# Seven block products for the down projection of a first feed-forward

## The diff under test

The down product becomes 7 parts of 11 steps (77 instead of 88), of the blocks of `w_down` and of the gated tensor or of sums of them. Parts 2, 4 and 6 accumulate onto the PSUM banks of parts 0, 2 and 4 and each is added into `XR` when it ends. The sums are made by GpSimd during the up product in 22 jobs, in one buffer `TW1`, with a store to new scratch tensors; the buffer lies where two of the 22 buffers of reloaded blocks are. GpSimd makes all low parts of reloaded blocks from the 23rd on, VectorE the 22 before. The up product's passes now accumulate products onto a PSUM bank after ScalarE has copied it, in place of VectorE's additions; for this two of the four token sums are negated, and the fifth and sixth product trade places.

```diff
-    SHAPE1 = [("X11", 0), ("X21", 1), ("T2", 5), ("T1", 4), ("X22", 6), ("T3", 2), ("T4", 3)]
+    SHAPE1 = [("X11", 0), ("X21", 1), ("T2", 5), ("T1", 4), ("T3", 2), ("X22", 6), ("T4", 3)]
+    DOWN1 = [(("a", 0, 0), ("b", 0, 1)), (("a", 1, 0), ("b", 1, 1)), (("s", 0), ("t", 2)), (("s", 3), ("t", 1)),
+             (("s", 1), ("t", 0)), (("s", 2), ("b", 1, 0)), (("a", 1, 1), ("t", 3))]
+    INTO1 = [((0, 1),), ((0, 1),), ((0, 0),), ((0, 0), (4, 0)), ((4, 0),), ((0, 0),), ((4, 1),)]
...
 # pe_ff1: an up pass, then the down product
-            out = self.s_bank(n, i)
+            out = self.f1_bank(n, (0, 2, 0, 1, 0, 1, 0)[i])
+            first, onto = i in (0, 1, 3), i not in (0, 1, 3)
...
-                elif i == 1:
-                    q.wait_ge(S.snp1, n)
-                else:
-                    q.wait_ge(S.ev1, 7 * (n - 1) + (1, 2, 3, 4, 6)[i - 2] if n else 0)
+                elif i == 2:
+                    q.wait_ge(S.snp1, 3 * n + 1)
+                elif i == 4:
+                    q.wait_ge(S.snp1, 3 * n + 2)
+                elif i == 5:
+                    q.wait_ge(S.snp1, 3 * n + 3)
+                elif i == 6:
+                    q.wait_ge(S.ev1, 3 * n + 2)
...
-        for w in range(88):
-            p, k = w // 22, w % 22
+        for w in range(7 * NK):
+            p, k = w // NK, w % NK
...
 # act_ff1: ScalarE's order in a pass
+        def taken_shared(n):
+            q.wait_ge(S.prd1, 7 * n + 3)
+            q.wait_ge(S.ev1, 3 * n)
+            q.act(self.u2[:, :], self.f1_bank(n, 0), ACT.Copy).then_inc(S.snp1)
...
             if n + 1 < NQ:
-                for b in (0, 5, 4, 2):
-                    high(n + 1, b)
+                high(n + 1, 0)
+                high(n + 1, 4)
+            taken_shared(n)
+            if n + 1 < NQ:
+                high(n + 1, 5)
...
+            taken_fifth(n)
...
 # dve_ff1: five of the additions after a product go
-        def shared(n):
-            q.wait_ge(S.prd1, 7 * n + 3)
-            q.tt(u2, p1, self.s_bank(n, 2), ALU.subtract).then_inc(S.ev1)
...
 # pool_ff1: the jobs
+        def weight_sums(j):
+            q.wait_ge(S.tl1, 4)
+            q.wait_ge(S.jd1, 32 * j)
+            q.dma(self.TW1[:, :, :], self.io["dn1"][2 * j:2 * j + 2, :, :, :].rearrange("i h p c -> p (i h) c")).then_inc(
+                S.jl1, 16)
+            a11, a21, a12, a22 = [self.TW1[:, x, :] for x in range(4)]
+            q.wait_ge(S.jl1, 48 * j + 16)
+            q.tt(a22, a21, a22, ALU.add).then_inc(S.jb1)
...
+            q.dma(self.io["s_s1"][j, :, :, :], self.TW1[:, :, :]).then_inc(S.jd1, 16)
...
+        def block_sums(j):
+            q.wait_ge(S.jd1, 32 * j + 16)
+            q.wait_ge(S.du1, 32 * j + 32)
...
-        for n in range(NQ):
-            added(n)
+        added(0)
+        for n in range(1, NQ):
+            added(n)
+            job(n - 1)
+        for x in range(NQ - 1, 2 * NK):
+            job(x)
+        q.wait_ge(S.dul1, 22)
+        for u in range(22, 7 * NK):
             u_low(u)
...
 # sp_ff1: u_load, the reload of a gated block
+            if u in (20, 21):
+                q.wait_ge(S.jd1, 32 * NK)
```

More of the change, by code:

```diff
@@ L381, in __init__ @@
         self.EU, self.EUR, self.EU_FREE = [], [], []
[L382 to L389, removed]
+        homes = [("g", k, 0, 1) for k in range(4)] + [("g", 4, 0, 2), ("g", 5, 0, 2), ("g", 4, 1, 6), ("g", 5, 1, 6)]
+        homes += [("a", k, 1, 7) for k in (0, 1, 2)] + [("a", 6, 1, 7), ("a", 7, 1, 7)]
+        homes += [("a", k, 1, 7) for k in (4, 5, 3)] + [("g", k, 1, 7) for k in range(4)]
         for which, k, half, free in homes:
@@ L395, in __init__ @@
             self.EU_FREE.append(free)
+        for x in range(2):
+            one = Area(nc, sq + 4096 * x, sq + 4096 * x + 4096)
+            self.EUR.append(Area(nc, one.lo + 2048, one.hi).get("eur", [P, 512])[:, :])
+            self.EU.append(tuple(one.get("eu", [P, 512], F32R)[:, :] for _ in range(2)))
+            self.EU_FREE.append(7)
+        self.TW1 = Area(nc, sq, sq + 8192).get("tw1", [P, 4, 512])
         w = Area(nc, lo + 4096, TOP)
@@ L1558, with f1_bank @@
     PAIRS1 = [(part, i) for i in range(PLAIN) for part in ("g", "v")]
-    SHAPE1 = [("X11", 0), ("X21", 1), ("T2", 5), ("T1", 4), ("X22", 6), ("T3", 2), ("T4", 3)]
-    E_FREE = {slot: max(w for w in range(88) if w % DW == slot) for slot in range(DW)}
+    SHAPE1 = [("X11", 0), ("X21", 1), ("T2", 5), ("T1", 4), ("T3", 2), ("X22", 6), ("T4", 3)]
+    def f1_bank(self, n, x):
+        return self.bank(4 * ((n + 1) % 2) + x)
+    DOWN1 = [(("a", 0, 0), ("b", 0, 1)), (("a", 1, 0), ("b", 1, 1)), (("s", 0), ("t", 2)), (("s", 3), ("t", 1)),
+             (("s", 1), ("t", 0)), (("s", 2), ("b", 1, 0)), (("a", 1, 1), ("t", 3))]
+    INTO1 = [((0, 1),), ((0, 1),), ((0, 0),), ((0, 0), (4, 0)), ((4, 0),), ((0, 0),), ((4, 1),)]
+    SQUARES1 = [(1, n) for n in range(4)] + [(0, n) for n in (4, 5, 6, 7, 0, 1, 2, 3)] + [(1, n) for n in range(4, 8)]
+    E_SLOT = [w % DW for w in range(74)] + [6, 7, 8]
+    E_FREE = {slot: max(w for w in range(77) if w < 74 and w % DW == slot or w == 68 + slot > 73) for slot in range(DW)}
     def f1_tile(self, x):
@@ L1588, in e_done, with squared1, added1, done1 @@
     def e_done(self, q, w):
-        p, k = w // 22, w % 22
-        if k < 21:
-            q.wait_ge(self.S.dk1, 21 * p + k + 1)
+        p, k = w // NK, w % NK
+        if k < NK - 1:
+            q.wait_ge(self.S.dk1, (NK - 1) * p + k + 1)
         else:
             q.wait_ge(self.S.dn1, 4 * p + 4)
+    def squared1(self, m):
+        t, n = self.SQUARES1[m]
+        return (self.S.ps if t else self.S.sF), len([x for x in self.SQUARES1[:m + 1] if x[0] == t])
+    def added1(self, m):
+        t, n = self.SQUARES1[m]
+        return (self.S.pa if t else self.S.aF), len([x for x in self.SQUARES1[:m + 1] if x[0] == t]) - 1
+    def done1(self, q, t, n):
+        q.wait_ge(self.S.fe1, 4 + n + 1 if t and n < 4 else 24 + n + 1 if t or n < 4 else 16 + n + 1)
+    def e_freed(self, q, p):
+        q.wait_ge(self.S.fe1, (4, 8, 12, 20, 24)[p])
     def e_sem(self, w):
         S = self.S
-        return (S.e0, S.e1, S.e2, S.e3, S.e4, S.e5, S.e6, S.e7, S.e8)[w % DW], 16 * (w // DW + 1)
+        slot = self.E_SLOT[w]
+        return (S.e0, S.e1, S.e2, S.e3, S.e4, S.e5, S.e6, S.e7, S.e8)[slot], 16 * self.E_SLOT[:w + 1].count(slot)
     def eu_sem(self, u):
@@ L1628, in part @@
                 xh, xl = self.sums1(name, k)
-                q.mm(out, h[:, ws], xh, k == 0, False)
-                q.mm(out, h[:, ws], xl, False, False)
-                t = q.mm(out, l[:, ws], xh, False, k == 3)
+                q.mm(out, h[:, ws], xh, first and k == 0, False, onto)
+                q.mm(out, h[:, ws], xl, False, False, onto)
+                t = q.mm(out, l[:, ws], xh, False, k == 3, onto)
             t.then_inc(S.prd1)
@@ L1636, in pe_ff1 @@
             for i in range(7):
[L1637 to L1640, removed]
-                elif i == 1:
-                    q.wait_ge(S.snp1, n)
-                else:
-                    q.wait_ge(S.ev1, 7 * (n - 1) + (1, 2, 3, 4, 6)[i - 2] if n else 0)
+                if i == 0:
+                    q.wait_ge(S.uev, 2 * (PLAIN + n - 1) if n else 0)
+                elif i == 2:
[6 more added lines that the diff above has]
+                    q.wait_ge(S.ev1, 3 * n + 2)
                 part(n, i)
-        for w in range(88):
-            p, k = w // 22, w % 22
+        for w in range(7 * NK):
+            p, k = w // NK, w % NK
             q.wait_ge(S.dwl1, w + 1)
[L1650 to L1654, removed]
+            q.wait_ge(S.dul1, w + 1)
+            if k == 0 and p < 2:
+                q.wait_ge(S.uev, 2 * (NFF - 1 + p))
+            elif k == 0:
+                self.e_freed(q, p - 2)
+            wh, wl = self.EWT[self.E_SLOT[w]]
+            uh, ul = self.EU[w % 22]
+            first, onto = k == 0 and p in (0, 1, 3, 5), p in (2, 4, 6)
             for n in range(4):
-                if w == 0:
-                    q.wait_ge(S.snp1, NQ)
-                    q.wait_ge(S.ev1, 7 * NQ - 6 if n < 3 else 7 * NQ)
                 out, ws = self.d_bank(p, n), slice(n * P, n * P + P)
[L1660 to L1663, removed]
+                q.mm(out, wh[:, ws], uh, first, False, onto)
+                q.mm(out, wh[:, ws], ul, False, False, onto)
+                t = q.mm(out, wl[:, ws], uh, False, k == NK - 1, onto)
+                if k == NK - 1:
                     t.then_inc(S.dn1)
-            if k < 21:
+            if k < NK - 1:
                 t.then_inc(S.dk1)
@@ L1742, in act_ff1 @@
         tap_value(1)
-        for b in (0, 5, 4, 2):
+        for b in (0, 4, 5, 2):
             high(0, b)
@@ L1747, in act_ff1 @@
         sums_high(3)
-        tap_value(2)
         for n in range(NQ):
+            i = PLAIN + n - 1
             if n:
-                tap_value(PLAIN + n - 1)
+                tap_gate(i)
+            tap_value(i)
             taken(n)
```

(203 more changed lines are left out.)

95 lines of the change are left out of this document (49 added, 46 removed), and 4 rows, old and new, of the table SHARED.

## What the kernel has to compute

```python
h2 = rms_norm(x, norm2_g)
up = h2 @ w_up                              # [1024, 1024] @ [1024, 2*2816]
up = causal_depthwise_conv(up, ffn_dw_w)    # width 3
gate, val = jnp.split(up, 2, axis=-1)
x = x + (jax.nn.silu(gate) * val) @ w_down  # [1024, 2816] @ [2816, 1024]
```

## Where the time went without the edit

| | |
|---|---|
| time, median of 3 runs | 2779.89 us (2778.55 to 2785.9) |
| profiled execution, own time | 2782.16 us |
| its span | 2780.5 us |
| TensorE busy | 2714.4 us (98%), 12219 matmuls |
| VectorE / ScalarE / GpSimd busy | 1758.4 / 1131.0 / 640.6 us |
| DMA | 414.45 MB, mean 149 GB/s |
| chain that ended last | TensorE 79%, VectorE 12%, ScalarE 4%, issue 3%, DMA 2%, GpSimd 1% |

### Profiler output for the unedited kernel

The page is one execution under the profiler, slowest core; times in us unless marked ns, Lnnn a source line. Parts: engine busy times, 40 slices in busy tenths (PEclk is TensorE's granted clock), DMA queues, the critical chain, the costliest instruction groups (busy, mean ns, idle before and its releaser), DMA issues.

```text
span 2780.5 us, 31459 instructions
## 1 busy us (share of the span) xinstructions
PE 2714.4 (98%) x12219; PEld 2197.0 (79%) x12219; DVE 1758.4 (63%) x2235; ACT 1131.0 (41%) x1590; POOL 640.6 (23%) x548
## 2 busy tenths in 40 slices
PE   9989999999999999999999999999999999999997
PEld 7877668788888788888878888766777888888886
DVE  6886554689999843243324444566548787776567
ACT  4423442343433443221235655665345322223543
POOL 1213111000110042010002222113423244444113
PEclk9999999999999999999999999999999999999999
DMA  3224532334444464344623232666543365657874
GB/s 123 84 83 140 145 80 103 140 104 122 130 121 121 157 234 138 117 150 157 214 84 102 69 99 85 173 183 189 195 169 125 137 213 188 204 189 248 262 251 133
DMA packets 147283, 414.45 MB, mean 149 GB/s; under 512 B 18616, under 2 KB 23352, under 8 KB 147136
## 3 DMA queue, kind: packets, MB, share of 16 engines
q1 hardware_dynamic: 115024, 309.97, 34.3%
q0 software_dynamic: 32112, 102.48, 11.9%
HBM read 309.46 MB, written 102.92 MB: 148 GB/s over the span
## 4 chain that ended last, share of the span: by engine, by line
PE 79%; DVE 12%; ACT 4%; issue 3%; DMA 2%; POOL 1%; SPq 0%; DVEq 0%; POOLq 0%; ACTq 0%
PE ps L218 77%; DVE cacc L189 3%; PE ps L221 2%; ACT PB L183 1%; POOL ga L186 1%; DVE cv L189 1%; DVE PB L189 1%; DVE tr L189 1%; DVE tl L186 0%; DVE YA L186 0%; DMA raw<-in_w_win 0%; DVE sqacc L186 0%; DVE ps L198 0%; DVE T L189 0%; DMA RBc<-scr_inv 0%
## 5 line engine op out<-in xcount | busy, mean ns | idle before, releaser
L218 PE MATMUL ps<-AH,wh 128*128 128x512 f32 (+1 forms) x1104 | 446.0, 404 | 19.4 <-DVE T L186 7.0
L218 PE MATMUL ps<-AH,wl 128*128 128x512 f32 (+1 forms) x1104 | 432.0, 391 | 0.0
L218 PE MATMUL ps<-AL,wh 128*128 128x512 f32 (+1 forms) x1104 | 431.6, 391 | 0.0
L218 PEld LDWEIGHTS ps<-AH,wh 128*128 128x128 f32 (+1 forms) x1104 | 206.6, 187 | 72.2 <-issue 10.4
L218 PE MATMUL ps<-stk,stk 128*128 128x512 f32 (+3 forms) x832 | 245.1, 409 | 12.8 <-DVE small L198 6.9
L218 PEld LDWEIGHTS ps<-AH,wl 128*128 128x128 f32 (+1 forms) x1104 | 206.5, 187 | 46.6
L218 PEld LDWEIGHTS ps<-AL,wh 128*128 128x128 f32 (+1 forms) x1104 | 207.0, 187 | 44.4 <-issue 2.9
L218 PEld LDWEIGHTS ps<-stk,stk 128*128 128x128 f32 x832 | 147.9, 191 | 83.2 <-issue 34.0
L186 DVE TENSOR_TENSOR wl<-raw,wh 128x1024 fp32r<-128x1024 f32 (+1 forms) x76 | 112.7, 1484 | 150.2 <-ACT wh L183 135.0
L218 PE MATMUL ps<-euh,ewt 128*128 128x512 f32 x640 | 198.8, 391 | 2.1 <-DVE eul L186 2.1
L186 POOL TENSOR_TENSOR wl<-raw,wh 128x1024 fp32r<-128x1024 f32 (+3 forms) x47 | 102.0, 2171 | 319.3 <-ACT wh L183 319.2
(11 more groups left out here) (324 smaller groups left out, 6373.6 us busy)
## 6 DMA issues: line engine op xcount, KB each, us to landing
ewr<-in_dn SPq DMA_DIRECT2D x88, 256.0 KB, 3.2
pwr<-in_w_up SPq DMA_DIRECT2D x38, 512.0 KB, 4.1
swr<-in_w_gu SPq DMA_DIRECT2D x38, 512.0 KB, 4.1
raw<-in_w_w2in SPq DMA_DIRECT2D x32, 512.0 KB, 4.2
scr_u<-cv SPq DMA_DIRECT2D x22, 512.0 KB, 2.6
eur<-scr_u SPq DMA_DIRECT2D x44, 256.0 KB, 3.4
scr_u<-uu SPq DMA_DIRECT2D x22, 512.0 KB, 8.6
alr<-in_dn POOLq DMA_DIRECT2D x11, 1024.0 KB, 9.9
```

Source lines behind the costliest of these rows:

```text
L218: return Issued(self, self.e.matmul(out, l, r, start=start, stop=stop, skip_group_check=onto))
```

## Measured

The edit cost 4.0% of the run time.

The changed kernel takes 2889.07 us (median of 4 runs, 2888.68 to 2894.26) against 2779.22 us before: a ratio of 1.0395, 95% interval 1.0374 to 1.0416. It is 110 us slower. The forecast was 2827 us. Stages are read from one profiled execution of each kernel, whose time lies within 6 us of the median.

The account below looks back on a forecast made before the run. The prediction took TensorE to bound both the up and the down product. From 2779.9 us it took off 30.6 saved, added 46 in the up product and 32 of standing in the down product: about 2827 us, range 2790 to 2862.

Parts of the forecast that it names:

- The saving: Down product: 88 to 77 steps of 12 matmuls, 132 fewer at 0.232 us each, save 30.6 us.
- The wait: Up product: fifth product waits for ScalarE's second PSUM copy, 2.2 us in each of 18 passes, 40 us.
- The clock: TensorE's granted clock behind waits in the up product's passes: the prediction had no term for it.
- The length of GpSimd's job: Up product: a job takes 20 to 23 us, more than a pass, adding some 6 us.
- The stand at step 20: Down product: step 20's block buffer overlaps the jobs' buffer and waits for all jobs; TensorE stands about 32 us.
- The other side that was named: Adding DMA early, jobs 15 us, neither wait, 3 us gap gone: about 2747 us; faster by over 0.3%: 0.11.

Follow-up runs that it names:

- the last order of copies: Changed kernel without GpSimd's jobs, ScalarE's three PSUM copies of a pass moved earlier, VectorE's last gate addition ahead of most next low parts: 2759.3 us.

## Looking back

### Why the prediction was right in its direction and wrong in its size

**The cause.** The change is 110 us slower because each up-projection pass but the last now stops TensorE for about 4 us. ScalarE's second PSUM copy, which the fifth product needs, stands in ScalarE's queue behind the rounding of weights that are completed by an adding DMA. The DMA lands later than the copy is needed. The waits come to 75 us in 18 passes (TensorE's idle time there grew by 77 in all), and the clock that falls after each one costs 40 us more. GpSimd's block sums make this larger: with them left out the waits were 2.7 instead of 4.2 us long and the kernel took 2832.5 us, so 57 of the 110 us hang on them and 53 don't. Two more runs show the two halves. With the block sums left out in both kernels, moving the copies ahead of the roundings (and VectorE's addition behind the fifth product ahead of its weight sums) took the time from 2832.5 to 2776.7 us. With 16 unused matmuls in front of each wait and nothing else changed, the kernel took 2847.3 instead of 2889.1 us, and the mean clock in the passes rose from 0.90 to 1.00.

**The saving was right.** The prediction took 30.6 us off for 132 matmuls fewer in the down product. With the block sums left out, that stage takes 209.4 us instead of 245.0: 35.6 us, the 30.6 and the waits of 3 us with their slow clock at the start of the old one.

**The wait was right in kind and place, short in size.** The prediction put 2.2 us in each of 18 passes, from the landing in the trace of before. Without the block sums it measured 2.7 us, with them 4.2. The difference between these two comes with their traffic: the median landing of the adding DMA went from 5.9 to 6.2 us and that of the 256 KB load from 3.9 to 5.6 (5.6 and 3.7 before the change). Using landings of the undisturbed stage for a stage that gets megabytes of new traffic per pass was the first error: 77 us of waits, where the forecast had 40 for them and 6 for long jobs.

**The clock was the step that failed.** The sum had no term for it, and it is the larger part of the 62 us by which the forecast was short: 40 us. The trace of before had the evidence. In the first steps of its down product TensorE waits 1.0 and then 2.1 us, up to 949.2 us, and this is the window behind these waits, with a clock of 0.50:

```profile
950.00:952.00 2.00, 2.00 (x6) 1.55 (x5) 1.96 (x3) 1.15 (x2) 0.00 (x0) 0.50 0.32 119
```

In the changed kernel the mean clock is 0.63 for the 4.4 us behind a wait of 3.2 us, where 13 matmuls start instead of 19. It fell to the lower level behind each of the 19 waits in its passes, the shortest of which was 2.2 us. Not every wait has this price. With the block sums left out three of the 18, of 2.7, 2.4 and 0.6 us, had no slow matmul behind them. With the copies moved as well, none of the 18 waits of 0.7 to 1.1 us had one. The page "TensorE: Matmul & The Clock Gate" of the Trainium skill, section "HAM oscillation — how this bites in real kernels", describes a loop in which each tile waits for a DMA and then starts at the lower clock again. The trace of the changed kernel agrees in kind, with 0.90 as the mean over its passes, though TensorE here waits for a copy that waits for the DMA, and the slow matmuls begin about 1 us behind the wait of 3.2 us.

**The length of GpSimd's job was right, but it cost nothing here.** The prediction added 6 us because a job of 20 to 23 us is longer than a pass of 19. Where jobs ran one behind the other, after the last adding DMA, four took 83 us from 1038.1 us on, 20.8 us each. But the passes were 25 us long, and GpSimd waited for the next weights 18 times (143.7 us) and for stores only three times (5.3 us). What the jobs did cost lay elsewhere. They delayed the weights' transfers, and they slowed VectorE: 352.6 us busy in the passes against 307.7 without them for the same instructions. With the old passes put back beside the jobs, VectorE was busy for 396.7 of 408.7 us and the kernel took 2823.4 us. So the new passes do relieve VectorE, but with their waits they are 66 us slower than the old ones, which lose some 42 us beside the jobs themselves (ratio 1.0153). In those passes of 21.5 us GpSimd waited for weights only 7 times, so the length of a job was close to a bound there.

**The stand at step 20 was right in kind, and half as long.** The prediction had TensorE wait 32 us at step 20 of the down product, where a buffer is taken over from the jobs. The timeline of the changed kernel:

```profile
1043.62 5.34 POOL L186 TENSOR_TENSOR tw<-tw 128x512 f32<-128x512 f32 x4 [4.76 <-DMA tw<-in_dn]
...
1117.18 0.58 POOL L228 DMA_DIRECT2D scr_t<-tw  x1 [0.30 <-POOL tw L186]
...
1127.53 0.76 PE L218 MATMUL ps<-euh,ewt 128*128 128x512 f32 x1 [13.99 <-DVE eul L186]
```

The last store is issued at 1117.18, and TensorE resumes at 1127.53 after 14.0 us. Only jobs 18 to 21 were left, because job n-1 follows the adding DMA for pass n, which runs one pass earlier. The last pass starts at 1033.4 us; job 18's load was issued 5 us and had landed 10 us into it, and the last job ended 88 us into it, where the prediction had 108. The prediction counted one job of some 20 us too many. With the slower matmuls behind the stand and some shorter waits, the jobs cost 22 us in this stage (231.2 against 209.4 us without them).

**The sum again, with what was measured:** saving 35.6 us, waits in the passes 77, slow clock behind them 40, the jobs' stand in the down product 22, all else 3.5; together 107 us between the spans of the two profiled executions. The forecast had 30.6, 46, nothing, 32 and nothing, so the saving and the stand missed in the other direction and hid 15 us of the error. The other side that was named, 2747 us with no wait at all, was nearly reached only by a kernel that leaves the block sums out and has all copies in good order, 2759.3 us.

**What stays open.** A kernel with the jobs and the last order of copies wasn't run, so whether the full change could be made faster than before isn't shown. An estimate speaks against it: a job of 20.8 us in each of 18 passes of 19.05 us adds 32 us to them, more than the 14 us that the down product gained with its stand. In the one run that had jobs and moved copies (2854.2 us), VectorE's sums ran beside GpSimd's and made new waits.

### What to carry to other kernels

Before a PSUM copy is made a step that the next products of the same tile need, read the queue of the engine that makes the copy, ahead of it: whatever waits for a transfer there becomes a wait of TensorE. A wait of a few us that comes back in every tile is priced twice, its own length and the slow matmuls behind it, about half as much again here (77 and 40 us, for waits of 2.2 to 6.6 us; waits of 0.7 us had no slow matmuls behind them). Read the granted clock behind any gap that the old trace already has. And take landings and VectorE times for a stage that gets a new stream of transfers and GpSimd sums from a stage that already has one.

### What the hardware showed that was not expected

Adding work made the kernel faster: 288 unused matmuls, 16 ahead of each of 18 waits, took it from 2889.1 to 2847.3 us.

Some of VectorE's operations on two SBUF tensors are much longer beside GpSimd's sums, up to 2.31 us for a low part that takes 1.22 us alone (the medians hardly differ, 1.23 and 1.22, so at least half of the low parts are as short as without the sums). Those that read PSUM aren't (means of 0.68 and 0.69 us). The page "GPSIMD Engine Reference" of the Trainium skill, section on specifications, says that GpSimd's SBUF interfaces are shared with VectorE and contended by VectorE instructions with two SBUF inputs; the trace agrees. In the changed kernel this is a low part in the time of four GpSimd sums:

```profile
745.26 7.20 POOL L186 TENSOR_TENSOR tw<-tw 128x512 f32<-128x512 f32 x4 [9.22 <-DMA tw<-in_dn]
749.00 2.31 DVE L186 TENSOR_TENSOR pwl<-pwr,pwh 128x1024 fp32r<-128x1024 f32 x1
```

These are the low parts of the changed kernel and then of the kernel without jobs (count, then min, median and max in ns, 600 us to about the end of the passes):

```profile
L186 DVE TENSOR_TENSOR pwl<-pwr,pwh x68: 684/1226/2312, 614.4 to 1029.9; 128x1024 fp32r<-128x1024 f32 x51, 128x512 fp32r<-128x512 f32 x17
```

```profile
L186 DVE TENSOR_TENSOR pwl<-pwr,pwh x68: 681/1218/1227, 616.2 to 996.9; 128x1024 fp32r<-128x1024 f32 x51, 128x512 fp32r<-128x512 f32 x17
```
